# A mixer run as tables of stages, five items in work at once, with the score matmuls in other banks

## What was changed

`front`, `rest`, `in_step` and `in_parts` are gone. Their bodies are cut into stages, and each engine takes the stages in the order of a table (`PE_ORDER`, `ACT_ORDER`, `DVE_ORDER`). The number beside a stage is its lag: in period t it works on item t - lag. There are 22 periods; the input projections of item t, the attention of item t - 1, the output projection of item t - 2, the second norm and half of the scores of item t - 3 and the other half of the scores of item t - 4 share a period. The scores go to the banks `O[0]` and `O[1]` (attention's) and no longer to `M1` and `T1`. The routing pieces are taken two at a time at five places (`behind`) of a period, from period 7 on, and what is left of them is finished at the end of period 17. The lead's pieces (`weights`) are taken from period 18 on. The sample item moves from place 3 to 4, the merged keys are made ahead of period 4, and GpSimd's casting copies of item i wait for the normalised input of item i - 2 from item 6 on. SyncE's loads and stores are put in the new order, and the store of `XTo` is a function of its own. `XTo` of an item is now written only when the store of the item before has landed. The arithmetic is the same.

```diff
@@ -103,8 +103,26 @@
     return max(w for w in range(NSUB + 2) if first_step(w) <= n)
 
 
-LEAD_PARTS = (2, 0, 2, 2)
-FILL = dict([(i, 1 + i % 2) for i in range(5, NT + 1)] + [(NT + 1, 2)])
+LAST = NT + 1
+PERIODS = LAST + 5
+FIRST_ROUTED = 7
+FRONT_STAGES = ("square_x", "kvq_out", "rms_qk", "gelus", "qkT_out", "x_scaled", "xnT", "qk_squares", "rope", "gv_squares", "xT", "kvq", "ugv", "qkT")
+PE_ORDER = (("catT", 2), ("qk_prev", 1), ("scores_23", 4), ("xT", 0), ("qk_own", 1), ("av_0", 1), ("weights", 0), ("spatial", 1), ("kvq", 0), ("av_1", 1),
+            ("xn2T", 3), ("weights", 0), ("ugv", 0), ("scores_01", 3), ("weights", 0), ("out", 2), ("weights", 0), ("qkT", 0), ("weights", 0), ("weights", 0), ("weights", 0))
+ACT_ORDER = (("square_x", 0), ("qkT_out", 1), ("rms_gv", 1), ("square_h", 3), ("exp_0", 1), ("scores_out_23", 4), ("exp_1", 1), ("kvq_out", 0), ("rms_qk", 0),
+             ("weights", 0), ("gelus", 0), ("weights", 0), ("squares_cat", 1), ("weights", 0), ("scores_out_01", 3), ("weights", 0), ("weights", 0), ("weights", 0), ("weights", 0))
+DVE_ORDER = (("h", 3), ("x_scaled", 0), ("gv_scaled", 1), ("catT", 2), ("behind", 0), ("mask_0", 1), ("xnT", 0), ("h_scaled", 3), ("behind", 0), ("attn_0", 1), ("mask_1", 1),
+             ("gate", 1), ("attn_1", 1), ("xn2T", 3), ("behind", 0), ("qk_squares", 0), ("behind", 0), ("rope", 0), ("behind", 0), ("gv_squares", 0), ("cat", 1), ("behind", 0), ("behind", 0))
+
+
+def stages_of(order, t):
+
+    for name, lag in order:
+        i = t - lag
+        if name in ("weights", "behind"):
+            yield name, t
+        elif (0 if name in FRONT_STAGES else 1) <= i <= LAST:
+            yield name, i
...
-def in_step(first, second):
-
-    live = [first, second]
-    while live:
-        live = [g for g in live if next(g, "end") != "end"]
-
-
-def in_parts(main, extra, parts):
-
-    k = 0
-    while next(main, "end") != "end":
-        for _ in range(parts[k] if k < len(parts) else 0):
-            next(extra, None)
-        k += 1
-    for _ in extra:
-        pass
...
-            for i in range(1, NT + 2):
-                if i >= 2 and i + NX - 2 <= NT + 1:
-                    load_item(i + NX - 2)
-                if i == SPOS - 1:
+            load_item(NX)
+            for t in range(4, PERIODS):
+                i = t - 3
+                if i <= LAST:
+                    sp.wait_ge(s["h"], 2 * body_items(i))
+                    if i + NX <= LAST:
+                        load_item(i + NX)
+                    ydst = y_s if kind_of(i) == SAMPLE else y_p[128 * sub_of(i):128 * sub_of(i) + 128, :]
+                    sp.dma_start(out=ydst, in_=ht[i % 2][0:rows(i), :]).then_inc(s[f"y_st{i % 2}"], 16)
+                if t == 4:
...
+                if t == LAST + 2:
+                    sp.wait_ge(s["qks"], each(LAST))
                     sp.dma_start(out=nk_p, in_=kf[:, :]).then_inc(s["nkp_st"], 16)
                     sp.dma_start(out=nv_p, in_=vf[:, :]).then_inc(s["nkp_st"], 16)
...
+                if 1 <= t - 4:
+                    store_scores(t - 4)
+                if t == SPOS + 2:
+                    sp.wait_ge(s["attn"], 2 * body_items(SPOS))
+                    sp.dma_start(out=iotai[:, :], in_=iotai_d).then_inc(s["iotai"], 16)
+                    sp.dma_start(out=codes[:, :], in_=codes_d).then_inc(s["iotai"], 16)
+                    sp.wait_ge(s["S_st"], 16 * (t - 4))
+                    for u in range(4):
+                        load_scores(0, u)
+                if t in (9, 11, 14):
+                    sp.wait_ge(s["S_st"], 16 * (t - 4))
+                    for u in range(4):
+                        load_scores({9: 1, 11: 2, 14: 3}[t], u)
+                if i <= LAST:
+                    store_xn2(i)
...
-                if i >= 2:
+                if 2 <= i < 6:
                     pool.wait_ge(s["xn"], each(i))
-                if i == 2:
+                elif i >= 6:
+                    pool.wait_ge(s["xn"], each(i - 2))
+                if i == 4:
                     pool.wait_ge(s["kv_all"], 32)
                 for k in (2 * i - 2, 2 * i - 1):
                     pool.dma_start(out=UTs[k * 2:(k + 1) * 2, :, 0:2048].rearrange("c p x -> p c x"), in_=UT_d[k * 2:(k + 1) * 2].rearrange("c p x -> p c x")).then_inc(s[f"UTs_cast{k // 8}"], 16)
                     pool.dma_start(out=Vs[k * 2:(k + 1) * 2, :, 0:2048].rearrange("c p x -> p c x"), in_=V_d[k * 2:(k + 1) * 2].rearrange("c p x -> p c x")).then_inc(s[f"Vs_cast{k // 8}"], 16)
-                if i == 2:
+                if i == 3:
                     pool.wait_ge(s["setup_d"], 3)
                     pool.memset(etile[:, :], 2.718281828459045).then_inc(s["epool"], 1)
                     pool.wait_ge(s["epool"], 1)
-                if i == 7:
+                if i == 10:
                     power(0)
-                if i == 10:
+                if i == 13:
                     power(1)
-                if i == 13:
+                if i == 15:
                     power(2)
...
-            def scores(i):
-                Pn = rows(i)
+            def scores(i, us):
                 pe.wait_ge(s["XT"], body_items(i))
-                for u in range(4):
-                    if u >= 2:
+                for u in us:
+                    if u < 2:
+                        pe.wait_ge(s["attn"], 2 * body_items(min(i + 2, LAST)) - 1 + u)
+                    else:
                         pe.wait_ge(s["R_out"], 4 * (i - 1) + u - 1)
                     for dc in range(8):
-                        m = pe.matmul((M1, T1f)[u % 2][0:Pn, :], lhsT=XTo[i % 2][:, dc, 0:Pn], rhs=Wc[:, dc, u * 512:(u + 1) * 512], start=(dc == 0), stop=(dc == 7))
+                        m = pe.matmul(O[u % 2][0:rows(i), :], lhsT=XTo[i % 2][:, dc, 0:rows(i)], rhs=Wc[:, dc, u * 512:(u + 1) * 512], start=(dc == 0), stop=(dc == 7))
                     m.then_inc(s["R_ps"], 1)
 
-            def rest(i):
-                kind, Pn, sl = kind_of(i), rows(i), i % 2
-                own, prev = prompts(i) % 3, (prompts(i) - 1) % 3
-                e0 = 4 * (prompts(i) - 1)
-                QT = QT2[sl]
-                if kind == PROMPT:
...
+            def project_out(i):
+                nxt = min(i + 1, LAST)
                 pe.wait_ge(s["catT"], body_items(i))
                 if i == 1:
                     pe.wait_ge(s["wout"], 128)
-                if kind == PROMPT:
-                    pe.wait_ge(s["sp_out"], prompts(i))
-                    pe.wait_ge(s["ex"], e0 + 4)
+                if kind_of(nxt) == PROMPT:
+                    pe.wait_ge(s["sp_out"], prompts(nxt))
+                    pe.wait_ge(s["ex"], 4 * prompts(nxt))
+                else:
+                    pe.wait_ge(s["so_out"], 1)
+                    pe.wait_ge(s["ss_ex"], 2)
                 for half in range(2):
                     for dc in range(8):
-                        m = pe.matmul((M0, M1)[half][0:Pn, :], lhsT=catT[:, dc, 0:Pn], rhs=wout_b[:, dc, half * 512:(half + 1) * 512], start=(dc == 0), stop=(dc == 7))
+                        m = pe.matmul((M0, M1)[half][0:rows(i), :], lhsT=catT[:, dc, 0:rows(i)], rhs=wout_b[:, dc, half * 512:(half + 1) * 512], start=(dc == 0), stop=(dc == 7))
                     m.then_inc(s["op_ps"], 1)
-                yield
+
+            def xn2_turned(i):
                 pe.wait_ge(s["xn2"], body_items(i))
-                eight_transposes(T1, xn2_b, Pn, s["xn2T_ps"])
+                pe.wait_ge(s["catT"], body_items(min(i + 1, LAST)))
...
 
+            stage = {"catT": cat_turned, "qk_prev": qk_first, "qk_own": qk_second, "xT": x_turned, "kvq": project_kvq, "ugv": project_ugv, "qkT": qk_turned,
+                     "spatial": spatial, "out": project_out, "xn2T": xn2_turned, "av_0": lambda i: attend(i, 0), "av_1": lambda i: attend(i, 1),
+                     "scores_01": lambda i: scores(i, (0, 1)), "scores_23": lambda i: scores(i, (2, 3))}
+            weights = lead()
             pe.wait_ge(s["early"], 6)
-            in_step(front(0), iter(()))
-            in_step(front(1), iter(()))
-            pe.wait_ge(s["setup_d"], 3)
-            for i in range(1, NT + 1):
-                if i == 2:
+            for t in range(PERIODS):
+                if t == 2:
+                    pe.wait_ge(s["setup_d"], 3)
+                if t == 4:
                     merged_keys()
-                in_step(rest(i), front(i + 1))
-            in_parts(rest(NT + 1), lead(), LEAD_PARTS)
-            pe.wait_ge(s["h"], 2 * (NT + 1))
-            scores(NT + 1)
+                if t == LAST + 1:
+                    next(weights, None)
+                for name, i in stages_of(PE_ORDER, t):
+                    if name != "weights":
+                        stage[name](i)
+                    elif t > LAST:
+                        next(weights, None)
+            for _ in weights:
+                pass
...
+            def xn2_weighted(i):
+                Pn = rows(i)
```

(121 more changed lines are left out.)

312 lines of the change are left out of this document (128 added, 184 removed).

## The program it belongs to

```python
# mixer, per token block of 128
xn = rms_norm(x, norm_mix_w)
q, k, v, u, gv = split(xn @ w_in)
q, k = rope(rms_norm(q)), rope(rms_norm(k))
u, gv = gelu(u), rms_norm(gelu(gv))
attn = sink_attention(q, k_band, v_band, sinks, mask)       # window of 128: own block and the one before
gm = u * (tril(w_spatial) @ gv + b_spatial)
h = x + concat(rms_norm(attn), rms_norm(gm)) @ w_out
# PEER
xn2 = rms_norm(h, norm_ffn_w)
s = (xn2 @ w_query) . sub_keys        # 8 heads x 2 x 128 scores
top-16 of each half, top-16 of the 256 sums, softmax        # "routing"
y = h + sum_k g_k * gelu(expert_u[k] . xn2) * expert_v[k]   # computed here as dense passes over the experts
```

## Where the time went without the edit

| what | before |
|---|---|
| median of 3 runs | 3024.39 us (3022.96 to 3248.0) |
| profiled execution | 3012.42 us |
| its span on the slowest core | 3010.6 us (cores 2998.6 to 3010.6) |
| mean granted TensorE clock of that core | 0.897 |
| busy PE / DVE / ACT / POOL | 2466.7 / 1647.7 / 923.9 / 407.7 us |
| PE busy tenths, 40 slices of 75.3 us | 3643354545465799999999999999999999999998 |
| DVE busy tenths | 3442566666556786665756755766757554331111 |
| PEclk tenths | 8666676767667899999999999999999999999999 |
| DMA tenths | 9899779988843687666776776666667665656668 |
| expert weights cast, DMA issues | UTs 32 and Vs 32, 1024 KB each, landing in 31.8 and 38.7 us |

### One profiled run, no edit

How to read it: one execution, slowest core, us unless ns; L and a number is a source line. 1 busy time by engine, 2 the same in 40 slices (tenths; PEclk the granted TensorE clock), 3 DMA queues, 4 the chain that set the end, 5 groups by cost and what they waited for, 6 DMA issues and landing times.

```text
span 3010.6 us, 50044 instructions; the slowest of 8 cores (2998.6 to 3010.6 us)
## 1 busy us (share of the span) xinstructions
PE 2466.7 (82%) x14881; PEld 1347.0 (45%) x15144; DVE 1647.7 (55%) x4918; ACT 923.9 (31%) x1906; POOL 407.7 (14%) x103
## 2 busy tenths in 40 slices
PE   3643354545465799999999999999999999999998
PEld 1321222222222466555555555555555555555543
DVE  3442566666556786665756755766657554331111
ACT  2333233333324333332322323323323233231111
POOL 1000030303030022202202202022022020000000
PEclk8666676767667899999999999999999999999999
DMA  9899779988843687666776776666667665656668
GB/s 174 125 131 130 126 109 157 136 142 133 145 81 115 195 285 251 205 214 203 216 223 202 220 222 208 213 204 213 212 201 224 207 203 194 210 194 216 222 231 270
DMA packets 192511, 569.22 MB, mean 189 GB/s; under 512 B 48352, under 2 KB 53632, under 8 KB 189648
## 3 DMA queue, kind: packets, MB, share of 16 engines
q1 hardware_dynamic: 168816, 488.42, 50.8%
q0 software_dynamic: 23440, 77.60, 21.6%
HBM read 605.25 MB, written 107.48 MB: 237 GB/s over the span
## 4 chain that ended last, share of the span: by engine, by line
PE 75%; DVE 9%; issue 6%; ACT 5%; DMA 5%; DVEq 0%; SPq 0%; ACTq 0%; POOL 0%; POOLq 0%
PE p_T L758 28%; PE p_O L785 10%; PE p_M L785 9%; PE p_T L785 5%; PE p_F L785 4%; PE p_F L713 4%; PE p_F L551 4%; PE p_M L700 3%; PE p_M L615 2%; PE p_T L615 2%; DMA s_UTb<-UTs 2%; DMA Ss<-s_Sst 2%; DMA s_win_b<-win 1%; PE p_T L545 1%; PE p_M L774 1%
## 5 line engine op out<-in xcount | busy, mean ns | idle before, releaser
L758 PE MATMUL p_T<-s_XTr,s_UTb 128*128 128x384 bf16 (+3 forms) x6144 | 1022.0, 309 | 15.6 <-DMA s_UTb<-UTs 12.3
L988 ACT ACTIVATE s_HT<-p_T 128x384 bf16<-128x384 f32 (+3 forms) x768 | 351.1, 457 | 1410.3 <-PE p_T L758 1410.3
L758 PEld LDWEIGHTS p_T<-s_XTr,s_UTb 128*128 128x128 bf16 x6144 | 581.4, 98 | 441.5 <-issue 30.7
L1394 DVE TENSOR_TENSOR s_HT<-s_HT,s_WT 128x128 bf16<-128x128 bf16 (+2 forms) x1024 | 274.0, 288 | 708.8 <-ACT s_HT L988 708.3
L511 POOL TENSOR_TENSOR s_Ge<-s_iotaf,s_Gd 128x128 f32<-128x128 f32 (+1 forms) x17 | 353.2, 20778 | 1398.0 <-DVE s_Gd L1309 1398.0
L785 PE MATMUL p_O<-s_Vb,s_HT 128*128 128x512 bf16 x1446 | 438.9, 380 | 9.8 <-issue 3.0
L785 PE MATMUL p_M<-s_Vb,s_HT 128*128 128x512 bf16 x1214 | 392.1, 379 | 6.4 <-DVE s_hb L1359 2.7
L927 ACT CAST s_WT<-p_F 128x512 bf16<-128x512 f32 x512 | 295.5, 580 | 13.9 <-PE p_F L713 13.8
L785 PE MATMUL p_T<-s_Vb,s_HT 128*128 128x512 bf16 x638 | 241.8, 379 | 4.5 <-ACT s_HT L988 1.6
L545 PE MATMUL p_T<-s_identb,s_xn_b 128*128 128x128 bf16 (+1 forms) x280 | 33.7, 296 | 254.5 <-DVE s_xn_b L1010 144.1
L785 PE MATMUL p_F<-s_Vb,s_HT 128*128 128x512 bf16 x570 | 216.0, 379 | 2.5 <-DVE s_hb L1359 2.5
(11 more groups left out here) (183 smaller groups left out, 2084.4 us busy)
## 6 DMA issues: line engine op xcount, KB each, us to landing
s_UTb<-UTs SPq DMA_DIRECT2D x384, 512.0 KB, 5.7
s_Vb<-Vs SPq DMA_DIRECT2D x384, 512.0 KB, 4.7
UTs<-UT POOLq DMA_DIRECT2D x32, 1024.0 KB, 31.8
Vs<-Vv POOLq DMA_DIRECT2D x32, 1024.0 KB, 38.7
Ss<-s_Sst SPq DMA_DIRECT2D x16, 1024.0 KB, 11.8
s_Sb<-Ss SPq DMA_DIRECT2D x64, 256.0 KB, 5.8
s_xt<-xp SPq DMA_DIRECT2D x17, 512.0 KB, 12.8
y_p<-s_ht SPq DMA_DIRECT2D x16, 512.0 KB, 9.8
```

The costliest lines, as they stand in the source:

```text
L758: mm = pe.matmul(A[:, c0:c1], lhsT=UTb[q % NRP][:, n % 2, dc * 128:(dc + 1) * 128], rhs=XTr[:, dc, base + c0:base + c1], start=(dc == 0), ...
L988: act.activation(out=HT[n % 3][:, c0:c1], in_=A[:, c0:c1], func=AF.Gelu).then_inc(s["gelu"], 1)
L1394: last = v.tensor_tensor(out=hv, in0=hv, in1=WT[:, s0:s1, n % NCH, :], op=ALU.mult)
```

## Timing with the edit

New time over old: 0.9719, so faster.

| | before | after |
|---|---|---|
| median | 3023.68 us (4 runs) | 2939.09 us (4 runs, 2937.47 to 3308.73) |
| ratio after / before | | 0.9719, 95% interval 0.9703 to 0.9735 |
| span of the profiled execution | 3010.6 us | 2936.2 us |
| first expert matmul of the main loop | 995.3 us | 913.1 us |
| from there to the end | 2015.3 us | 2023.1 us |

The change saves about 84.6 us (74.4 us between the spans of the two traces). In the two traces the main loop starts 82.2 us earlier and is no shorter. In some executions one or both dies run slower at a lower granted clock; the ratios leave these out, and where they shift a median by more than 2 us the other executions are given in its place.

The account below looks back on a forecast made before the run. The prediction took the chain of waits inside each mixer item as the bound. It summed 168 + 15 - 40 - 10 + 20 = 153 us, so 3024 becomes about 2871 us, between 2800 and 2960 in 8 of 10 cases.

Parts of the forecast that it names:

- Direction and cause of the old period: Mixer: no engine is full; waits in the chain inside an item, 15.6 us of about 51, bound it.
- Period of 39 us over 14 items, 168 us: Mixer: other items' stages fill VectorE's waits, so the period becomes 39 us; 12 us gained over some 14 items, 168 us.
- The other side, a period of 48 to 51 us from late stores: Mixer: if stores land late and each period waits, the period stays at 48 to 51 us; time near 3050 us.
- Periods of 39 us ask for more than the DMA engines have (44 us of transfers an item): Mixer while weights are cast: DMA is 0.86 busy, 44 us an item, more than a 39 us period offers.
- Lead overlapped, 15 us: Between last item and main loop: the 69 us lead now overlaps the last periods, gaining perhaps 15 us.
- Part-filled periods, minus 40 us: Start and end of the mixer: two or three more part-filled periods cost 40 us.
- The leftover routing, minus 10 us: Mixer: leftover routing, finished in one go, costs 10 us.
- The score store, plus 20 us: Mixer: the score store that held an item up for 44.5 us may or may not return; 20 us counted as gained.

## Looking back

### Why the prediction was right or wrong

The main cause of the measured outcome: the reordering removes the mixer's waits on its own chain, but up to about 800 us the DMA engines are full with the bfloat16 copies of the expert weights, so the mixer's own stores and loads land late. With the copies cut to a sixteenth of their bytes, while the main loop read as much as ever, the changed kernel took 2722.43 us and the kernel before 2982.86 us, so the same change is then worth 260 us in place of 85.

From the sixth to the fourteenth item both kernels take 407 us, 50.9 us an item, at a DMA share of 0.86 before and 1.00 after. The changed kernel is not held at 50.9 us in every item, though. Five of the eight steps from item to item take 40.8 us on average and three take 60.95, 56.65 and 85.68 us. In these three VectorE waits 22.0, 11.6 and 45.5 us for a load of scores for routing (a side task), and that load had waited for the store of the same scores: in the longest of them the store took 29.70 us and the load 14.82. The 65.7 us between item 14 and item 17 are most of what the change gave (146.7 us before, 80.95 after). They come from short last periods: with a sixteenth of the copies they are 68 us.

Where the time went, us gained by the change in each stretch:

| stretch | all copies | a sixteenth of the copies, in both kernels |
|---|---|---|
| start to item 6 | 10.9 | 83.1 |
| item 6 to 14 | 0.0 | 99.5 |
| item 14 to 17 | 65.7 | 68.4 |
| item 17 to the main loop | 5.6 | 7.1 |

Point by point:

- **Direction and cause of the old period: right.** The forecast said that the chain inside an item, not an engine, bounds the mixer. With a sixteenth of the copies, the kernel before still needed 50.9 us an item, though the DMA share fell from 0.86 to 0.21.
- **Period of 39 us over 14 items, 168 us: the period right, the sum wrong.** The order of stages gives it: 38.5 us an item with a sixteenth of the copies, and 40.8 us with all of them in the five steps without a load for routing. From item 1 to item 14 the change gained 16 us and not 168. The term that was put at nothing is the landing time of transfers where one waits for another and an engine waits for both: the forecast took the DMA engines' 0.86 for a risk to the outcome and left it out of the sum. Waits of ScalarE and VectorE for transfers rose from 40.9 to 271.9 us between 100 and 900 us.
- **The other side, a period of 48 to 51 us from late stores: the average came, its picture did not.** Not each period waited: the steps take 36.9 to 85.7 us. The price put on it, 3050 us, counted the extra periods of the deeper pipeline as a cost, and the end of the mixer was a gain.
- **Periods of 39 us ask for more than the DMA engines have (44 us of transfers an item): not so for single items, open for the stretch.** The five steps of 40.8 us ran with the copies in flight, at a DMA share of 0.99 to 1.01. The mixer needs its own transfers at once, and the copies only by the main loop, so copies can fall behind: the last one was issued at 652.7 us and they landed until about 800. Whether a mixer without the three long waits would hold 41 us over the whole stretch is not shown. What has to fit in any case is the total ahead of the main loop. By the DMA shares the engines were busy for about 806 us of the 995.3 before and 849 of the 913.1 after (worked out). The forecast's main loop, 153 us earlier, would start at 842 us. So the total left it next to no room.
- **Lead overlapped, 15 us: over-estimated.** Item 17's output projection to the main loop went from 42.9 to 37.2 us, 6 us.
- **Part-filled periods, minus 40 us: wrong sign.** With a sixteenth of the copies the first item's output projection comes 10 us later than in the kernel before (93.12 against 82.87), and with all of them 5 us later. At the other end items 14 to 17 gain 65.7 us, where three items at the forecast's 12 us would give 36: the last periods hold few stages and are short. The leftover routing, minus 10 us, was not measured by itself.
- **The score store, plus 20 us: wrong sign.** The single wait of 44.5 us for a score store became several. One wait of VectorE for the sample's values, 50.4 us, is due to the order of the copies: with GpSimd's old pacing it is gone and the kernel took 2911 to 2913 us. The others are due to the shared score buffer only in small part: with the store cut into two halves, each with a period of time, ScalarE's wait for the store fell from 92.8 to 19.5 us and the five short steps from 40.8 to 37.1 us, but the three long ones rose from 67.8 to 76.5 us on average, the sum of the waits stayed (269.8 us), and the kernel took 2951.15 us.

2939.09 us lies inside the stated range of 2800 to 2960, but that is partly luck: the forecast of 153 us is neither what the new order gives by itself (260) nor what it gives beside the copies (84.6), and too high a gain in the middle was partly offset by a cost at the ends that came as a gain. Three things are not settled. One is the pace that full DMA engines allow over the whole stretch. Another is whether the limit under the copies is the DMA engines themselves or the memory behind them; no run here separates the two. The third is how much of the loss would go, with all the copies in place, if VectorE used the routing's loads later: no run here moved them, so their part is read from the traces.

### What to carry to other kernels

Look at each item and not only at the average: of two kernels with the same 50.9 us an item, one took it evenly, held by every item's own chain, and the other in short steps and three long ones that hold waits for loads. In an engine that works in a fixed order, a side task's wait for a load stops the main task as well; the first thing to try is to put such pieces where their data has certainly landed. Before counting on overlap, add up all transfers that must be through before the next stage and compare them with its new, earlier start; and give a price to each store that a load waits for, at the landing time beside the background traffic (24.2 us here for 1 MB, 4.0 with the traffic nearly gone). A sum of waits that stays when one buffer is relieved does not show that the buffer cost nothing: here the short steps became shorter and the long ones longer.

### What the runs showed of the hardware

- The casting copies keep the DMA engines busy for long. From the shares of the software queue, 22.4% of 2936.2 us with full copies and 5.1% of 2720.8 us with a sixteenth, the 59.0 MB written that differ took 519 us of all 16 engines, about 114 GB/s (worked out). The source is float32, so they read twice as much, 118.0 MB, or about 227 GB/s read. A comparison with the plain transfers of the main loop (252 to 289 GB/s at a DMA share of 0.78 to 0.93, between 800 and 900 us with a sixteenth of the copies) has to say which side it counts; the 143 GB/s at a share of 1.00 in the mixer count such a copy once, by the bytes written. The Trainium skill, "DMA: Bandwidth & Descriptors", section "SWDGE vs HWDGE vs iDMA", states that a transfer that changes the type can only be issued from GpSimd; in the trace all of them are in GpSimd's queue, and no run here tried another.
- The landing time of the same 1 MB score store was 4.0, 9.4 and 24.2 us with a sixteenth, a half and all of the copies' bytes in the changed kernel, and 6.3 and 11.8 us with a sixteenth and all of them in the kernel before. There a full copy landed in 31.8 to 38.7 us and not 135.6 to 145.2, so fewer were outstanding at a time.
- TensorE's mean granted clock over items 6 to 14 was 0.70 before, 0.74 after and 0.81 with a sixteenth of the copies, and its matmuls were busy for 215.38, 193.97 and 190.46 us. Busy time did not follow the clock in proportion: within the changed kernel it was 23.50 us in a step at 0.82 and 24.66 us in the step at 0.64, and 26.9 us a step before at 0.70. What else made the matmuls shorter was not tested. TensorE did not bound any of the three.
